# First gate folded into the output weights on GpSimd, one-operation residual, an expert piece fetched earlier

## The edit

- POOL multiplies each half of units 2 to 15 in place by the columns' gate (`gate_w_out`), counted by `wo_gated`. ACT's `high_w_out` waits for it. For unit 2 it stands at the end of POOL's attention plan, for the others behind the roots of the norms (`g_rsd`), all in one run, in the order of the plan. The gate row's DMA now signals `rows_out`; its place in SP's queue is the same.
- `residual` is as before for block 0, whose units aren't gated. For blocks 1 to 11 it is one operation, `x1` = sum x token factor + `x1`. What waited on `x1_add` waits on `y_free` now.
- The buffers `x1T` move out of the way of piece 8, whose load goes to SP's queue between `moe_load(1)` and the store of row block 1, behind two waits: the last gate multiplication, and the four additions of block 0.

```diff
-        x1T = [arena.take((140 + 2 * i) * K, 4, P) for i in range(2)]
+        x1T = [None, arena.take(156 * K, 4, P)]
...
+        x1T[0] = brow[:].rearrange("p (a b) -> p a b", b=P)
...
-            sp.dma_start(gate1_b[:], modrow_d[0:1, :].partition_broadcast(P)).then_inc(res_in, 16)
+            sp.dma_start(gate1_b[:], modrow_d[0:1, :].partition_broadcast(P)).then_inc(rows_out, 16)
...
             def store_x1(nb, u):
-                sp.wait_ge(x1_add, end_of(2 * MODB + nb, LT - 1) + 1)
+                sp.wait_ge(y_free, end_of(2 * MODB + nb, LT - 1) + 1)
...
             moe_load(1)
+            sp.wait_ge(wo_gated, 2 * (2 * OUT_BLOCKS - 2))
+            sp.wait_ge(x1_add, LT)
+            moe_load(PRE - 2)
             store_x1(1, 2 * OUT_BLOCKS - 1)
...
-            sp.wait_ge(x1_add, N_OUT)
-            sp.wait_ge(lg_part, LT * MODB)
-            moe_load(PRE - 2)
...
             def turn_x1(nb, tile):
-                pe.wait_ge(x1_add, end_of(2 * MODB + nb, tile) + 1)
+                pe.wait_ge(y_free, end_of(2 * MODB + nb, tile) + 1)
...
             def high_w_out(u, c):
+                if u >= 2:
+                    sc.wait_ge(wo_gated, 2 * (u - 2) + c + 1)
                 sc.activation(wo_hi[u % 3][:, two, :], wo_raw[u % 3][:, two, :], ACT.Copy).then_inc(wo_high, 1)
...
+            def gate_w_out(u, c):
+
+                two, nb = slice(2 * c, 2 * c + 2), wo_block(u)[0]
+                if c == 0:
+                    po.wait_ge(wr_in[u % 3], wo_count(u))
+                if (u, c) == (2, 0):
+                    po.wait_ge(rows_out, 32)
+                gate = gate1_b[:, nb * NB:(nb + 1) * NB].unsqueeze(1).broadcast_to([P, 2, NB])
+                po.tensor_tensor(wo_raw[u % 3][:, two, :], wo_raw[u % 3][:, two, :], gate, ALU.mult).then_inc(wo_gated, 1)
...
+                elif kind == "split_hi" and g == 1:
+                    gate_w_out(2, i)
...
+            for kind, a, tile, lo, hi in OUT_PLAN:
+                if kind == "split":
+                    gate_w_out(a, tile)
...
             def residual(p, tile):
+                scale = g_rs[:, LT * group + tile:LT * group + tile + 1]
+                if p:
+                    if (p, tile) == (MODB, 0):
+                        ve.wait_ge(x1_add, LT)
+                    ve.wait_ge(y_free, n - 1)
+                    ve.scalar_tensor_tensor(x1[:, tile, cols], y_bank(n), scale, x1[:, tile, cols], ALU.mult, ALU.add).then_inc(y_free, 1)
+                    return
                 if n >= 2:
                     ve.wait_ge(x1_add, n - 1)
-                ve.scalar_tensor_tensor(gated[n % 2], y_bank(n), g_rs[:, LT * group + tile:LT * group + tile + 1], gate1_b[:, cols],
-                                        ALU.mult, ALU.mult).then_inc(y_free, 1)
+                ve.scalar_tensor_tensor(gated[n % 2], y_bank(n), scale, gate1_b[:, cols], ALU.mult, ALU.mult).then_inc(y_free, 1)
                 ve.wait_ge(y_free, n + 1)
                 ve.tensor_tensor(x1[:, tile, cols], x1[:, tile, cols], gated[n % 2], ALU.add).then_inc(x1_add, 1)
```

More of the change, by code:

```diff
@@ L611, in build_layer @@
             sem(n) for n in ("pv_full", "o_set", "o_free", "ot_full", "mix_high", "mix_low"))
-        wo_high, wo_low, wo_half = sem("wo_high"), sem("wo_low"), sem("wo_half")
+        wo_high, wo_low, wo_half, wo_gated = sem("wo_high"), sem("wo_low"), sem("wo_half"), sem("wo_gated")
         g_rsd = sem("g_rsd")
@@ L665, in wo_count, with wo_block @@
             return 16 * (len(range(u % 3, NW, 3)) + u // 3 + 1)
+        def wo_block(u):
+            return (u // 2, 0, u % 2) if u < 2 * MODB else (u % MODB, 1, u // MODB - 2)
         def wait_unit(eng, u):
@@ L781, in load_w_out @@
             def load_w_out(u):
-                nb, group, c = (u // 2, 0, u % 2) if u < 2 * MODB else (u % MODB, 1, u // MODB - 2)
+                nb, group, c = wo_block(u)
                 part = slice(c * 4 * NB, (c + 1) * 4 * NB)
@@ L1748, in take_x1 @@
                 if last and tile < LT - 1:
-                    sc.wait_ge(x1_add, end_of(2 * MODB + nb, tile) + 1)
+                    sc.wait_ge(y_free, end_of(2 * MODB + nb, tile) + 1)
                     square_x1(nb, tile)
@@ L1772, in _ @@
                 if (kind, a) == ("route", MODB - 1):
-                    sc.wait_ge(x1_add, end_of(3 * MODB - 1, tile) + 1)
+                    sc.wait_ge(y_free, end_of(3 * MODB - 1, tile) + 1)
                     sc.dma_start(x1_block(MODB - 1, tile), x1[:, tile, D - NB:D]).then_inc(rows_out, 16)
@@ L1781, in _ @@
                 if nb == MODB - 1:
-                    sc.wait_ge(rows_out, 16 + 16 * LT)
+                    sc.wait_ge(rows_out, 32 + 16 * LT)
                 cols = slice(nb * NB, (nb + 1) * NB)
@@ L1957, in _ @@
             po.wait_ge(x1_out, 16 * LT * (MODB - 1))
-            po.wait_ge(rows_out, 16 + 16 * LT)
+            po.wait_ge(rows_out, 32 + 16 * LT)
             po.indirect_dma_start(rows_0, None, x1_d[1], bass.IndirectOffsetOnAxis(ap=rows_idx[0], axis=0)).then_inc(rows_0_in, 16)
@@ L2279, in _ @@
             ve.tensor_tensor(w_route, w_router, mul2[:].unsqueeze(2).broadcast_to([P, KD, N_EXP]), ALU.mult).then_inc(route_set, 1)
-            ve.wait_ge(res_in, 32)
+            ve.wait_ge(res_in, 16)
+            ve.wait_ge(rows_out, 32)
             ve.wait_ge(g_rsd, 3)
@@ L2330, in last_squares @@
                 last = x1[:, LT - 1, D - NB:D]
-                ve.wait_ge(x1_add, N_OUT)
+                ve.wait_ge(y_free, N_OUT)
                 ve.wait_ge(e_sqd, LT * MODB - 1)
```

## The computation

```python
a = rms_norm(o_mla.reshape(B, T, MLA_OUT), g_out_mla)
b = rms_norm(o_na.reshape(B, T, NA_WIDTH), g_out_na)
x = x + mod_lat[:, 2] * (jnp.concatenate([a, b], axis=-1) @ w_out[l])
h2 = modulate(rms_norm(x, g_norm2[l]), mod_lat[:, 3], mod_lat[:, 4])
x = x + mod_lat[:, 5] * expert_choice_ffn(h2, ...)
```

## The kernel as it stood

| | before |
|---|---|
| median of 3 runs | 1972.55 us (1971.76 to 1973.77) |
| the profiled execution | 1973.06 us, span of its trace 1971.2 us |
| PE busy | 1893.7 us (96%) |
| PE weight loads | 1220.9 us (62%) |
| DVE busy | 909.6 us (46%) |
| ACT busy | 461.6 us (23%) |
| POOL busy | 201.9 us (10%) |
| DMA | 603.34 MB, mean 306 GB/s |
| granted clock of PE, mean | 0.996 |

### Its profile

The page is one execution under the profiler, slowest core; times in us unless marked ns, Lnnn a source line. Parts: engine busy times, 40 slices in busy tenths (PEclk is TensorE's granted clock), DMA queues, the critical chain, the costliest instruction groups (busy, mean ns, idle before and its releaser), DMA issues.

```text
span 1971.2 us, 26157 instructions
## 1 busy us (share of the span) xinstructions
PE 1893.7 (96%) x10242; PEld 1220.9 (62%) x10242; DVE 909.6 (46%) x1875; ACT 461.6 (23%) x1224; POOL 201.9 (10%) x434
## 2 busy tenths in 40 slices
PE   4999999999999999999999999999989899998999
PEld 2579888888889999888875334435344353534433
DVE  5568887773266776645755231303113031221343
ACT  4233323122256766631142100000000000000000
POOL 0003112011134543100000000000000000000000
PEclk9999999999999999999999999999999999999999
DMA  9967988883122112352549999999999999999999
GB/s 403 420 230 288 345 312 283 292 305 107 62 68 81 58 47 71 141 214 86 212 166 395 420 429 431 432 428 433 430 432 431 430 432 430 431 430 431 414 427 368
DMA packets 70451, 603.34 MB, mean 306 GB/s; under 512 B 6829, under 2 KB 24493, under 8 KB 35257
## 3 DMA queue, kind: packets, MB, share of 16 engines
q1 hardware_dynamic: 56736, 590.06, 73.9%
q10 hardware_dynamic: 13160, 10.03, 1.5%
q0 software_dynamic: 432, 1.57, 0.2%
HBM read 584.85 MB, written 16.79 MB: 305 GB/s over the span
## 4 chain that ended last, share of the span: by engine, by line
PE 53%; DMA 8%; DVE 1%; ACT 0%; issue 0%; DVEq 0%; ACTq 0%
PE SM L1416 9%; PE TM L1416 9%; DMA arena<-in_w_twos 7%; PE TM L1468 6%; PE SM L1468 6%; PE TR L1363 2%; PE MJ L1363 2%; PE SN L1403 1%; PE TM L1152 1%; PE TM L1180 1%; PE TM L1182 1%; PE SM L1182 1%; PE SM L1180 1%; PE TM L1181 1%; PE SM L1181 1%; DMA wor<-in_w_out 1%
## 5 line engine op out<-in xcount | busy, mean ns | idle before, releaser
L1416 PE MATMUL SM<-arena 128*64 128x512 f32 x1024 | 251.5, 612 | 27.6 <-DMA arena<-in_w_twos 27.6
L1416 PE MATMUL TM<-arena 128*64 128x512 f32 x1024 | 243.8, 595 | 0.0
L2093 DVE SCALAR_TENSOR_TENSOR arena<-arena,csil 128x512 f32<-128x512 f32 x240 | 180.4, 752 | 13.2 <-DMA arena<-in_w_mod 3.2
L1416 PEld LDWEIGHTS SM<-arena 128*64 128x64 f32 x1024 | 71.9, 138 | 163.1 <-issue 161.6
L1416 PEld LDWEIGHTS TM<-arena 128*64 128x64 f32 x1024 | 77.6, 139 | 147.2 <-issue 147.2
L1468 PE MATMUL TM<-arena,cst 128*64 128x512 f32 x512 | 116.9, 598 | 0.0
L1468 PE MATMUL SM<-arena,cst 128*64 128x512 f32 x512 | 114.9, 597 | 0.0
L2002 DVE TENSOR_TENSOR wl<-wr,wh 128x1024 fp32r<-128x1024 f32 (+3 forms) x59 | 74.5, 1265 | 70.3 <-ACT wh L1538 70.3
L1538 ACT ACTIVATE wh<-wr 128x1024 fp32r<-128x1024 f32 (+3 forms) x59 | 62.4, 1083 | 188.8 <-PE TN L928 140.4
L2425 DVE TENSOR_TENSOR brow<-cst,rope_t 128x512 f32<-128x512 f32 x7 | 4.8, 692 | 219.6 <-PE MJ L1389 219.6
L1793 ACT CAST y_hi<-arena 128x512 fp32r<-128x512 f32 x31 | 19.2, 618 | 368.1 <-DVE arena L2473 341.8
(11 more groups left out here) (456 smaller groups left out, 3703.5 us busy)
## 6 DMA issues: line engine op xcount, KB each, us to landing
arena<-in_w_twos SPq DMA_DIRECT2D x68, 4096.0 KB, 23.2
arena<-in_w_mod SPq DMA_DIRECT2D x96, 1024.0 KB, 6.4
arena<-in_w_first SPq DMA_DIRECT2D x41, 2048.0 KB, 11.9
arena<-in_w_last SPq DMA_DIRECT2D x15, 2048.0 KB, 23.7
wr<-in_w_na SPq DMA_DIRECT2D x24, 1024.0 KB, 6.8
wor<-in_w_out SPq DMA_DIRECT2D x16, 1024.0 KB, 5.2
xT<-in_tokens_t SPq DMA_DIRECT2D x4, 1536.0 KB, 12.8
arena<-in_w_qkv SPq DMA_DIRECT2D x8, 640.0 KB, 5.2
```

What stands on the lines that cost most here:

```text
L1416: mm = pe.matmul(GU[b][64 * e:64 * e + CAP, :], xsT[:, k, 64 * e:64 * e + CAP], w[:, 2 * (b // 2) + e, (b % 2) * NB:(b % 2 + 1) * NB], sta ...
L2093: ve.scalar_tensor_tensor(acc, row, c, acc, ALU.mult, ALU.add).then_inc(mod_step, 1)
```

## On the chip

The kernel needs nearly the same time, 0.28% more.

| | before | after |
|---|---|---|
| median | 1972.35 us (8 runs, 1971.75 to 1973.77) | 1978.03 us (8 runs, 1976.53 to 1979.24) |
| the profiled execution | 1973.06 us, span 1971.2 | 1978.29 us, span 1976.4 |
| first matmul of the experts | 1053.18 us | 1058.94 us |

The ratio is 1.0028, 95% interval 1.0017 to 1.0039: the changed kernel is slower by 5.7 us, where 5.5 us and 1978.0 were forecast.

The account below looks back on a forecast made before the run. The expert stage was taken as bound by its weight stream, and the projection before it by PE, so PE stalls there move everything after. 5.8 + 0.1 - 0.4 = +5.5 us on 1972.55 gave 1978.0 us, range 1974.3 to 1980.3.

Parts of the forecast that it names:

- (a): Output projection: POOL's gates delay late-loaded unit 3, seventh matmul +5.8 us; other units cost nothing.
- The order of turns: At unit 3: second gate, first subtraction, unit 4's gate, second subtraction, each engine waiting out the other's whole instruction; +5.8 us.
- two other pairs: Earlier trace: DVE scaling beside POOL took 1.30 us, median 0.28; POOL power beside DVE's subtraction 1.66, alone 0.55.
- Rival B: At unit 3 the gate delays PE, but POOL doesn't hold up the subtraction: 3.3 us, total 1975.4 to 1976.4; chance 0.24.
- D: Output projection: slower POOL gates or more lost DVE turns, PE waits for unit 4 too; +8 to +11 us; chance 0.07.
- The formula 3g - 1.3: Unit 3's delay with turns, for gate duration g: 2.6 to 6.6 us over the bounds.
- (b): PE's clock falls after standing at unit 3, mostly hidden under the second wait: 0.1 us, bounds 0 to 0.3.
- (c): Projection's end: one-operation residual in blocks 1 to 11 brings the third tile's logits copy earlier; gain 0.4 us.
- (d): Piece 8 loaded inside the projection: DMA queue ends 5 us earlier, but the expert stage gains 0.
- the sign of (c) being wrong: First expert matmul 5.8 us or more later than 1053.18, instead of 5.4.
- The two ways in which I had said that it would fail: First expert matmul to the end changes by more than 2 us, or unit 3 lands at another time than 878.6.

Follow-up runs that it names:

- runs 3 and 4: 3: changed kernel with POOL's multiplication replaced by a one-input copy in place, 1973.77 us; 4: replaced by a zero fill that reads nothing, 1972.6 us.
- Run 6: Changed kernel with useless small matmuls in PE's queue before each half of unit 3, to keep PE busy through the wait; 1978.02 us.
- run 2: Changed kernel with piece 8 issued behind the router's last matmul, as in the kernel before; 1978.18 us.
- runs 7 and 8: 7: changed kernel with units 2 and 3 left ungated, 1972.95 us; 8: changed kernel with mask and expert piece 9 issued behind units 3 and 4, 1974.97 us.
- Run 10: Changed kernel, units 2 and 3 ungated, mask and piece 9 issued behind unit 4, POOL's first gate after unit 3's last split; 1970.93 us.
- run 9: Kernel before with only SP's order changed: mask and expert piece 9 issued behind units 3 and 4; 1971.59 us.

## Afterwards

### Why the prediction was right

**(a) The gate at unit 3**, forecast +5.8 us, measured +5.1 (887.57 less 882.49). Gates that waited for nothing took 2.34 to 2.38 us against 2.36, extrapolated from the earlier trace rows:

```profile
L1947 POOL TENSOR_TENSOR wor<-wor,arena x28: 2340/2402/3392, 834.8 to 1005.7; 128x1024 f32<-128x1024 f32 x28
...
L2276 DVE TENSOR_TENSOR wol<-wor,woh x32: 1204/1217/3267, 805.8 to 1013.3; 128x1024 fp32r<-128x1024 f32 x32
```

(Line 1947 and line 2276 of the changed kernel, ns minimum/median/maximum. The subtraction's median is its undisturbed size, the gate's lies a little above the 2.34 to 2.38, and the maxima hold a wait.) The order of turns came out as written: second gate, first subtraction, unit 4's gate, second subtraction. Of the 0.7 us too much, 0.18 are an earlier landing and 0.4 lie in the handovers. Unit 4's gate ends at 886.42 (880.78 + 5.64), 2.21 us behind the first subtraction's end at 884.21, and the second subtraction ends 1.09 us behind that gate, at 887.51: an instruction that has stood for the other engine takes 0.13 to 0.15 us less than the 1.22 and 2.36 of a fresh one, three times in this chain. That DVE's subtraction is held up at all was argued from two other pairs; here it is shown, by runs 3 and 4 with its cause. Rival B gave 3.3 us, and falls; so does D, as PE stood for no other unit. The formula 3g - 1.3 holds for the gate as it was, and not for operations of 1 us (runs 3 and 4).

The other units cost nothing, as said: in the whole projection PE's weight loads waited for a split two times, and the gates of unit 2 lie from 834.8 to 839.5, where PE's waits are what they were.

**(b) The clock**, forecast 0.1 us with 0.3 as its upper bound, measured 1.2: the six matmuls behind the second wait took 2.59 us (887.57 to 890.16), before 1.36. This step was mis-sized. The argument was that the matmuls between the waits hide the slow time, and they did: the first six took 3.31 us (884.26 to 887.57) where they had taken 1.49, and of the second stand, forecast as some 2 us, 0.38 were left. But from the earlier trace rows I took it that the clock would be back soon after the second wait, and it was 0.50 until 890. Run 6 confirms the size by another way (1.04).

**(c) The residual**, forecast -0.4 us, measured -0.6: 6.34 us of delay at the transposes, 5.77 at the third tile's logits. The transposes gained nothing, behind the clock-keeping matmuls, and the copy of the logits 0.57; that is the way that was forecast, with a little more in it than the 0.40 us of PE's stand. The 16 us less of DVE (893.5 against 909.6) gave no more than that. Nor is it the 30 us of the additions taken out, since DVE's busy time counts its waits for POOL. Groups of DVE from 800 to 1045 us in the changed kernel:

```profile
L2276 DVE TENSOR_TENSOR wol<-wor,woh 128x1024 fp32r<-128x1024 f32 x32 | 53.6, 1683 | 8.4 <-ACT woh L1728 8.4
```

The 32 subtractions hold 53.6 us, where 32 x 1.217 are 38.9: some 15 us of waiting, which PE felt at unit 3 alone.

**(d) Piece 8**, forecast 0, measured 0 (run 2).

So 5.1 + 1.2 - 0.6 = 5.7 us, and 5.76 at the first expert matmul; forecast 5.8 + 0.1 - 0.4 = 5.5. Errors of 0.7 and 0.2 us on one side and 1.1 on the other nearly cancel, and that the total came within 0.2 us is luck; the turns, which are most of it, are not. The 5.8 us at the first expert matmul that the prediction named as the sign of (c) being wrong was no sharp sign: 5.76 came with (c) right, as the errors of (a) and (b) move the same number. The two ways in which I had said that it would fail didn't come: the expert stage kept its length within 0.5 us, and unit 3 landed at 878.4.

**Where my expectations of the experiments failed**: in runs 3 and 4 it was the formula, in run 6 the median, which shows nothing of the microsecond in the trace. In runs 7 and 8 it was one step: I had looked for two-input operations of DVE only in the split. They took the gates from the split and put them beside the residual's additions, which the first blocks still have. The new one-operation residual, with one of its two large inputs in PSUM, isn't held up: none of its 44 takes over 752 ns. A row of it from the changed kernel's DVE timeline, begun inside a gate that runs from 889.7 to 892.1:

```profile
890.36 0.75 DVE L2316 SCALAR_TENSOR_TENSOR arena<-SN,st,arena 128x512 f32<-128x512 f32 x1 [2.85 <-PE SN L1187]
```

Run 10's experts begin 0.93 us earlier than those of run 9. Of that 0.41 was there at the last transpose before the projection, and 0.34 still at the transposes of the last block (1037.94 and 1038.28); at the third tile's logits it is 0.91 (1038.37 and 1039.28). The difference, 0.57 us, is the residual's gain again, the same as in (c). What stays open is whether run 10 is faster than the kernel before in the median.

### What to carry to other kernels

Before work is moved to an idle POOL, look not at how idle it is but at whether its result stands between a late load and a waiting PE, and at which DVE operations with two SBUF inputs will run beside it: each then waits until the POOL operation that reads beside it has ended, and what is queued behind waits with it. When a stall is removed by an earlier load, the same operations run beside something else, so look there too. And 30 us less of an engine that nobody waits for is worth what its last operation is worth, here 0.6 us.

### What was not expected of the hardware

- The forecast took the turns from two other pairs; how strict they are no row had shown. At unit 3 DVE and POOL took turns in both directions: with gates queued on POOL, a 1.22 us subtraction took 2.18, then 3.27 us, and the 2.36 us gate took 3.34. Against a POOL operation that reads no SBUF (fill, 0.96 us) there was no wait at all.
- PE stood 3.87 us, and the granted clock was then 0.50 from 884 to 890, with PE busy for 5.4 of those 6 us; in the kernel before, one stand of 2.62 us had brought a fall and another of the same length none. In runs 3 and 7, stands of 1.60 and 1.13 us brought none.
